# Fewer and longer transfers for the last two weight panels of a transformer layer

## The diff under test

The last two panels come in two and four pieces instead of four and five. Each piece is a contiguous range of the columns that a partition holds, 8 KB, 4 KB or 2 KB long, with the list of blocks and columns in it. For the last cut by columns to be contiguous too, the host lays the last block of w_down out by quarters of the columns in another order. TensorE waits once per piece and runs the same matmuls in the same order.

```diff
-ALL, WHOLE = slice(None), slice(0, HALF)
+WHOLE = slice(0, HALF)
 LAST_COLS = [slice(0, 256), slice(256, HALF)]
-PIECES = [[(ALL, k, ALL, WHOLE) for k in range(4)],
-          [(ALL, k, ALL, WHOLE) for k in range(3)] + [(ALL, 3, ALL, cols) for cols in LAST_COLS]]
+PIECES = [[(0, 2 * D, [(0, WHOLE), (1, WHOLE)]), (2 * D, 4 * D, [(2, WHOLE), (3, WHOLE)])],
+          [(0, 2 * D, [(0, WHOLE), (1, WHOLE)]), (2 * D, 3 * D, [(2, WHOLE)])]
+          + [(3 * D + HALF * n, 3 * D + HALF * n + HALF, [(3, cols)]) for n, cols in enumerate(LAST_COLS)]]
...
-                for k, at in enumerate(PIECES[n == len(PANELS) - 1]):
-                    sp.dma_start(by_rows(slot_of(name))[at],
-                                 by_rows(a[name[0]][name[1]])[at]).then_inc(last_in[n - len(PANELS)][k], 16)
+                for piece, (lo, hi, _) in enumerate(PIECES[n == len(PANELS) - 1]):
+                    sp.dma_start(slot_of(name)[:, lo:hi], a[name[0]][name[1]][:, lo:hi]).then_inc(last_in[n - len(PANELS)][piece], 16)
...
-                name = PANELS[n]
-                for piece, at in enumerate(PIECES[n == len(PANELS) - 1]):
-                    pe.wait_ge(last_in[n == len(PANELS) - 1][piece], 16)
-                    _, k, _, cols = at
-                    for half in range(2):
-                        ins = pe.matmul(acc[TOK * half:TOK * half + TOK, cols], act_of(k), by_rows(slot_of(name))[:, k, half, cols],
-                                        start=False, stop=n == len(PANELS) - 1 and cols == LAST_COLS[-1])
+                final = n == len(PANELS) - 1
+                for piece, (lo, hi, parts) in enumerate(PIECES[final]):
+                    pe.wait_ge(last_in[final][piece], 16)
+                    w = slot_of(PANELS[n])[:, lo:hi].rearrange("p (k f n) -> p k f n", k=len(parts), f=2)
+                    for at, (k, cols) in enumerate(parts):
+                        for half in range(2):
+                            ins = pe.matmul(acc[TOK * half:TOK * half + TOK, cols], act_of(k), w[:, at, half, :],
+                                            start=False, stop=final and cols == LAST_COLS[-1])
                 ins.then_inc(panel_used, 1)
...
+def last_by_columns(w):
+
+    w = w.copy()
+    w[-1, :, 3 * D:] = w[-1, :, 3 * D:].reshape(P, 2, 2, HALF // 2).transpose(0, 2, 1, 3).reshape(P, D)
+    return w
...
-        "w_down": panels(i["w_down"][0]),
+        "w_down": last_by_columns(panels(i["w_down"][0])),
```

More of the change, by code:

```diff
@@ L241, in slot_of @@
             return ring[:, n * PANEL:(n + 1) * PANEL]
-        def by_rows(w):
-            return w.rearrange("p (k f n) -> p k f n", k=4, f=2)
         ps = ctx.enter_context(nc.psum_tensor("ps", [P, 8 * 512], F32))
```

## The program it belongs to

```
h = rms_norm(x, mlp_norm)
x = x + square(relu(h @ w_up)) @ w_down      # w_up 1024 x 4096, w_down 4096 x 1024
return rms_norm(x, final_norm)
```

## Where the time went without the edit

| | |
|---|---|
| median of two runs | 231.63 us |
| profiled execution: time, span of its slowest core | 231.2 us, 229.6 us |
| spans of the eight cores | 226.8 to 229.6 us |
| TensorE matmul busy | 195.4 us, 85% of the span |
| VectorE, ScalarE busy | 67.6 us, 55.4 us |
| read from HBM | 72.88 MB, mean 319 GB/s |
| DMA queue of the weights | 94.5% of 16 engines' span |
| chain that ended last | DMA 49%, TensorE 44% |

### One profiled run, no edit

How to read it: one execution, slowest core, us unless ns; L and a number is a source line. 1 busy time by engine, 2 the same in 40 slices (tenths; PEclk the granted TensorE clock), 3 DMA queues, 4 the chain that set the end, 5 groups by cost and what they waited for, 6 DMA issues and landing times.

```text
span 229.6 us, 2589 instructions; the slowest of 8 cores (226.8 to 229.6 us)
## 1 busy us (share of the span) xinstructions
PE 195.4 (85%) x1073; PEld 104.4 (45%) x1073; DVE 67.6 (29%) x131; ACT 55.4 (24%) x111; POOL 5.4 (2%) x12
## 2 busy tenths in 40 slices
PE   7989999999999999999997999967755676676581
PEld 7789988998334745554432342312211121121020
DVE  0298589915311793471202021000001000100001
ACT  3396499504102452342121020010100010010001
POOL 1000100010200000000000000000000000000000
PEclk9999999999999999999999999999999999999977
DMA  7999999899999999999999999999999999999931
GB/s 175 255 358 309 345 337 362 294 371 338 344 334 340 342 342 348 337 348 337 331 334 338 333 357 334 348 350 350 344 344 318 337 348 345 334 324 301 313 125 46
DMA packets 10596, 73.31 MB, mean 319 GB/s; under 512 B 1312, under 2 KB 2761, under 8 KB 4442
## 3 DMA queue, kind: packets, MB, share of 16 engines
q1 hardware_dynamic: 10336, 72.98, 94.5%
q10 hardware_dynamic: 250, 0.18, 0.2%
HBM read 72.88 MB, written 0.27 MB: 319 GB/s over the span
## 4 chain that ended last, share of the span: by engine, by line
DMA 49%; PE 44%; SPq 2%; DVE 2%; ACT 1%; issue 1%; POOLq 0%; DVEq 0%
DMA ring<-w_down 25%; PE ps L425 17%; DMA ring<-w_up 14%; DMA ring<-w_q 6%; PE ps L444 5%; PE ps L446 4%; PE ps L445 4%; DMA ring<-w_mk 4%; PE ps L438 2%; PE ps L750 2%; SPq L341 1%; DVE w_lo L1025 1%; PE ps L736 1%; PE ps L695 1%; PE ps L626 1%; DVE m_lo L1045 1%
## 5 line engine op out<-in xcount | busy, mean ns | idle before, releaser
L425 PE MATMUL ps<-ring,h2T 128*64 128x512 f32 x128 | 29.9, 599 | 8.3 <-DMA ring<-w_up 8.0
L425 PE MATMUL ps<-ring,uT 128*64 128x512 f32 x96 | 23.2, 603 | 12.6 <-DMA ring<-w_down 11.9
L425 PE MATMUL ps<-ring,own 128*64 128x512 f32 x128 | 29.4, 599 | 0.1
L425 PEld LDWEIGHTS ps<-ring,h2T 128*64 128x64 f32 x128 | 9.0, 136 | 26.4 <-issue 21.5
L1277 DVE TENSOR_SCALAR u<-ps,rs 128x512 f32<-128x512 f32 x4 | 3.0, 751 | 58.1 <-PE ps L425 58.1
L999 ACT ACTIVATE uT<-ps 128x512 f32<-128x512 f32 x4 | 2.4, 597 | 69.7 <-PE ps L809 69.7
L425 PEld LDWEIGHTS ps<-ring,uT 128*64 128x64 f32 x96 | 6.3, 136 | 28.3 <-issue 14.9
L425 PEld LDWEIGHTS ps<-ring,own 128*64 128x64 f32 x128 | 8.5, 136 | 15.2 <-issue 15.0
L1025 DVE TENSOR_TENSOR w_lo<-ring,w_hi 128x1024 fp32r<-128x1024 f32 (+1 forms) x12 | 13.3, 1152 | 5.7 <-ACT w_hi L857 5.7
L857 ACT ACTIVATE w_hi<-ring 128x1024 fp32r<-128x1024 f32 (+1 forms) x12 | 11.5, 998 | 9.6 <-PE ps L446 5.5
L438 PE MATMUL ps<-ring,uT 128*64 128x512 f32 (+1 forms) x36 | 9.8, 656 | 3.9 <-DMA ring<-w_down 3.8
(11 more groups left out here) (223 smaller groups left out, 263.8 us busy)
## 6 DMA issues: line engine op xcount, KB each, us to landing
ring<-w_up SPq DMA_DIRECT2D x16, 1024.0 KB, 30.7
ring<-w_gate SPq DMA_DIRECT2D x6, 2048.0 KB, 24.5
ring<-w_down SPq DMA_DIRECT2D x12, 1024.0 KB, 33.6
ring<-w_o SPq DMA_DIRECT2D x3, 2048.0 KB, 32.9
ring<-w_q SPq DMA_DIRECT2D x2, 2048.0 KB, 17.0
ring<-w_out SPq DMA_DIRECT2D x2, 2048.0 KB, 32.5
ring<-w_down SPq DMA_DIRECT2D x7, 512.0 KB, 29.0
ring<-w_mv SPq DMA_DIRECT2D x2, 1024.0 KB, 16.0
```

Of the source, the lines that this page charges most:

```text
L425: ins = pe.matmul(acc[TOK * half:TOK * half + TOK, :], act_of(k), w[:, k, HALF * half:HALF * half + HALF], start=first and k == 0, stop=la ...
```

## A guess before measuring

The prediction took the landing of the last panel's parts, then leftover matmuls and a fixed tail, to bound the end. It summed 231.6 - 0.5 (rows) + 0.6 (waits) - 0.1 (clock) = 231.6 us, range 230.1 to 233.1.

## On the chip

The edit saved 0.65% of the run time.

The changed kernel took 230.5 us in the median against 231.82 us for the one before, measured again beside it. The ratio is 0.9935, with a 95% interval of 0.9918 to 0.9952: a small gain, 1.5 us (1.1 to 1.9). It is clear of the measurement's uncertainty and well inside the 2% within which a kernel counts as the same. The medians are over all the runs, the ratio over the undisturbed ones.

A forecast was written before the change was run, and what follows sets the result against it.

The forecast's parts named there:

- What bounds the end: At the last eight microseconds: the landing of the last panel's parts, then leftover matmuls, then a fixed tail left alone.
- The longer rows: In the last two panels' transfers: 4 MB moving in longer rows lands earlier, at most 1.2 us, counted as 0.5 us saved.
- The joined waits: At the last panel's start: its first two quarters wait for one transfer, adding up to 1.1 us, counted as 0.6 us.
- The clock: TensorE's granted clock in the last panel: joined pieces give 2.2 us of work but leave similar gaps; -0.1 us on average.
- Fewer transfers: In issuing the last two panels' transfers: fewer issues save nothing where the DMA engines are full anyway.

## Afterwards

### Why the prediction was right on the band and short of the gain

The main cause of the measured gain is that the weights of the last two panels come in three transfers of 1 MB where there had been six of 512 KB. With TensorE's waits and the last transfers held alike, the joined transfers alone made the kernel 0.69% faster, 1.6 us: its ratio to the kernel before was 0.9974 (0.9951 to 0.9997) with them and 1.0043 (1.0018 to 1.0067) without, on one chip.

The forecast was 231.6 us, no change, in a range of 3 us; the kernel measured 230.5 us, a gain of 1.5 us. That the time lies inside the range is owed to its width: one of the terms was too small by two thirds.

- **What bounds the end.** The prediction had TensorE wait for each part of w_down, and the end set by the landing of the last panel, then its matmuls, then a fixed tail. That held. In the profile after the change, the chain on the slowest core is transfers of w_down until 219.07 us, then 3.67 us of matmuls. From the end of those to the next step of the tail (222.87 to 223.64 us) it takes 0.8 us, as before (224.27 to 225.06).
- **The longer rows, put at 0.5 us.** This is the term that was mis-sized. It came from 343 GB/s of one stretch against 313 of another on core 0, 1.2 us, which was then cut to 0.5 because a stretch between them moved only 304. Measured, the joins are worth 1.6 us. In the traces of the two kernels that differ in nothing else, the first megabyte of the last panel lands 0.8 us sooner behind w_down 5 (9.75 us against 10.54, means of eight cores); between the kernel before and the changed one it is 1.1 us (9.3 against 10.5). The rate was the wrong thing to price it by. The changed kernel's core 0 moves 306 GB/s in that middle stretch too, and from 208 to 217 us it moves 323, not 343. Over all eight cores that last stretch has 319 GB/s before and 321 after, so next to nothing was to be had from the rate. But a mean rate doesn't tell when the last of the 16 increments of a transfer's semaphore comes, which is what TensorE waits for. In the very last transfer it comes 2.2 us behind the mean increment with 512 KB transfers ahead of it (four profiles) and 1.5 us behind it with 1 MB ones (five profiles).
- **The Trainium skill on this term.** The page "DMA: Bandwidth & Descriptors", section Bandwidth, advises batching transfers to at least 1 MiB for three quarters of the peak. The direction agrees with these runs: 1 MB transfers against 512 KB ones, 1.6 us. Its table is of transfers issued from GpSimd with the pair's other core idle; here SyncE issues, and all eight cores read.
- **The joined waits, put at +0.6 us.** With before's transfers and only the waits joined, the kernel was slower by 1.0 us (0.4 to 1.6), and on another chip by 0.5 us (-0.3 to 1.3). By the mean span of all eight cores it was 0.6 us (0.3 to 0.9) and 0.4 us (0.0 to 0.7). The term has the right sign, and its size lies inside all four intervals.
- **The clock, put at -0.1 us.** The sign fits and the size can't be told apart from a few tenths. In the profile before, cores 0 and 3 ran the last panel in part at the lower of the two clocks (granted 0.50), 5.53 and 5.33 us, and they were the slowest two of eight. The other six took 4.4 us. After the change no core fell, and all took 3.66 us but one with 3.95. On the six, the distance from w_down 5's landing to the end of the last panel shrank from a mean of 13.55 us to 13.12 us for all eight after, 0.4 us; so in this one pair of executions the two slowed cores may make up the rest of the 1.5 us between the two profiled spans (229.6 and 228.1 us). Over all profiles such a core appears in 6 of 32 with before's transfers and 2 of 40 with joined ones of the changed shape. But the gain is not that of a few slowed cores. Over twelve executions of the changed kernel on another chip, the four fastest cores of each ended 1.4 us sooner than those of the kernel before (1.1 to 1.7), and all eight 1.5 us sooner. Between the two kernels that differ in the joined transfers alone it is 1.3 us (0.9 to 1.6) for the four fastest and 1.5 us for all. An estimate from these: the clock has at most 0.3 us of the 1.6. No run held the clock. (The prediction also had joined pieces give 2.2 us of work at a time; they gave 1.94.)
- **Fewer transfers, put at nothing.** Three small transfers more, which bring the number back to nine, left the landings where they were (9.65 us) and gave 0.9986 (0.9958 to 1.0015). By the landings the term is nothing. By the mean span of the cores, that kernel is 0.7 us (0.5 to 0.9) faster than the one before, where the change itself was 1.5 us faster on another chip, and 1.1 us on a third with three met waits added, so some tenths of a microsecond are possible. The layout of the last block by column halves, alone, gave 1.0011 (0.9980 to 1.0041): nothing that shows. Beside joined transfers it was worth 0.2 us of the cores' mean span (0.0 to 0.5).
- **The sum.** With -0.5, +0.6 and -0.1 the forecast was 231.6 us, no change. With the first term at 1.6 and the second at its measured 1.0 it would have been 230.9. The mean span of the cores on one chip closes to about the same gain: -1.5 us for the joined transfers, +0.6 for the waits and -0.2 for the layout beside them, against 1.1 us measured there with the whole change and three waits that are already met. The forecast of "no change" missed a gain of 1.5 us because the loss had been sized well and the saving at a third.

What stays open: whether the length of a row (8 KB against 4 KB) or the size of a transfer (1 MB against 512 KB) does it. The two kernels built to part them, 1 MB transfers of two 4 KB blocks that lie apart and 512 KB ones of 8 KB rows over half the partitions, were 1.27% and 2.65% slower than before for reasons of their own. Up to some tenths of a microsecond may lie in the number of transfers. Why the last increment of a transfer lags less behind the mean with joined transfers is open too.

### What to carry to other kernels

When a stream of transfers sets the pace, don't cut its last megabytes fine in order to start the matmuls early: here 512 KB pieces bought an earlier start worth 0.5 to 1.0 us and cost 1.6 us by their later landings. Where a transfer is cut, cut it along the columns, over all partitions, in one contiguous run per partition: the two other shapes tried here were slower by 2.65% and 1.27%. Whether the very last quarter should be cut, as it is in all these kernels, was not tested. Size such a change by the time from one landing to the next on every core, not by the mean rate of a stretch on one core.

### What the runs showed of the hardware

- **The same rate, an earlier last share.** From 208 to 217 us the eight cores move 319 GB/s in the mean with 512 KB transfers and 321 with 1 MB ones. The last of the 16 increments of the very last transfer comes 2.2 us behind the mean one in the first case and 1.5 us in the second.
- **Half the partitions, two thirds of the rate.** Transfers of 64 rows of 8 KB moved 240 GB/s from 208 to 217 us on core 3, at a DMA share of 1.03; the same core had moved 333 from 200 to 208 us with transfers of 128 rows. The other cores fell alike, to between 228 and 250. The kernel was 2.65% slower. The Trainium skill's page "DMA: Bandwidth & Descriptors", section "The descriptor swizzle", says that in a transfer to 128 partitions, partitions 0 to 63 are written through the even ports and 64 to 127 through the odd ones. A transfer to one half would by that use one half of the ports, which is an inference; the lower rate agrees with its direction, and the trace doesn't show ports.
- **Two blocks that lie apart.** With 1 MB transfers that take 4 KB, skip 4 KB and take 4 KB on each partition, the stream moved 252 GB/s for 5 us on core 0 and 266 to 303 on the others, after 328 to 340. The kernel was 1.27% slower.
- **A wait that is already met is free.** With a met wait between two blocks the matmul pairs keep their 0.43 us, and the last panel its 3.66 us on six of eight cores.
- **A fall of the clock costs 1.7 us at the end.** The last panel takes 3.66 us at full clock and 5.36 us where the clock fell to a granted 0.50, behind 2.77 us of idleness on one core. Idleness alone doesn't tell: another core of the same run, idle for 2.35 us, took 3.66 us.
